# A two-block transformer on one core: several waits of TensorE moved, and a tail by token halves

### What is the reference?

```python
proj = h @ w_in
sc_b, sc_c, sc_v, sc_z, ssd_z, ssd_xbc, ssd_dt, mq, mz = _split(proj, EVEN_SPLITS)
y_a = sc_b * causal_depthwise_conv(sc_c * sc_v, sc_conv_w)
y_a = y_a * jax.nn.silu(sc_z)
xbc = jax.nn.silu(causal_depthwise_conv(ssd_xbc, ssd_conv_w) + ssd_conv_b)
xs, bm, cm = _split(xbc, (SSD_WIDTH, SSD_GROUPS * SSD_STATE, SSD_GROUPS * SSD_STATE))
...
dt = jax.nn.softplus(ssd_dt.astype(jnp.float32) + ssd_dt_bias.astype(jnp.float32))
a = -jnp.exp(ssd_a_log.astype(jnp.float32))
y_b = ssd_chunked(xs, dt, a, bm, cm) + xs * ssd_d.astype(jnp.float32)[:, None]
y_b = y_b.reshape(b_, l_, SSD_WIDTH) * jax.nn.silu(ssd_z.astype(jnp.float32))
y_b = y_b.reshape(b_, l_, SSD_GROUPS, SSD_WIDTH // SSD_GROUPS)
y_b = y_b * lax.rsqrt(jnp.mean(y_b * y_b, axis=-1, keepdims=True) + EPS)
y_b = (y_b.reshape(b_, l_, SSD_WIDTH) * ssd_norm_w.astype(jnp.float32)).astype(x.dtype)
y_m = memory_attention(mq, mem_n, w_mk, w_mv) * jax.nn.silu(mz)
return x + jnp.concatenate([y_a, y_b, y_m], axis=-1) @ w_out
```

### What does the change do?

- The opening: the loads of the memory tiles, of the columns of x and of the tiles of x wait for units used by TensorE, and ScalarE's and VectorE's pieces for them stand at later units. ScalarE does a one-column copy ahead of its first wait.
- The time-step product has the 32 weight columns (as a 128-column slice) as the loaded operand and 256 tokens moving; the 32 x 256 sum is transposed back, and the steps after it stand two units later.
- The transposes of each state-space group's result stand in the next group's units (for the last, in `eout`'s), through the PSUM bank `ps_y`. The loops over groups are written out.
- The first load of the short convolution's operands stands behind the last group's state product.
- The last four units of `oout` are multiplied for the first 128 tokens and then for the others. The final norm is done for each half, with the gain multiplied in ahead, the scaling shared by VectorE and ScalarE, and the stores (by SyncE) by half and block. Three zero units at the stream's end are gone.

```diff
+        out_v = halves(io["out"])
+        for t in range(TH):
+            for b in (0, 2, 1, 3):
+                s_ = fin_ready if b < 2 else fin_act
+                sp.wait_ge(s_, 2 * t + b % 2 + 1)
+                sp.dma_start(out_v[:, t, b * NBW:(b + 1) * NBW], res[:, b, t, :]).then_inc(fin_out, 16)
+        sp.wait_ge(fin_out, 16 * 8)
...
-        pool.wait_ge(raw_landed[0], 16)
         for b in range(2):
-            load_tile(mem_v, At(b), b % 2, [])
+            load_tile(mem_v, At(b), b % 2, [(unit_used, RING + 3 + b)])
...
+        norm(0)
         for n in range(4):
+            pool.wait_ge(unit_used, RING + 12 + n)
             if n:
                 pool.wait_ge(x_in, 16 * n)
             if n == 3:
                 pool.wait_ge(turn_lo, 2 * TURN["mem"] + 2 + 2)
             pool.dma_start(x_c[n][:, :, :], io["x_cols"][:, 4 * n:4 * n + 4, :]).then_inc(x_in, 16)
-        norm(0)
         for b in range(2):
             load_tile(x_v, At(b), b, [(squared, b + 3)])
...
+            if last:
+                pool.wait_ge(s_y, 4)
+                all_stored(STORED["sc"] + 2)
+                load_short(0)
...
-        for j in range(2):
-            if j:
-                pool.wait_ge(c_ut, 2 * j)
-                pool.wait_ge(c_wt, 2 * j)
-            else:
-                pool.wait_ge(turn_lo, 2 * TURN["x4"] + 2)
...
+        def last_units(u, src, chunk, bank):
+
+            for n in range(SPLIT_T):
+                pe.wait_ge(lo_ready, u + n + 1 + RING)
+            for t in range(TH):
+                out = acc[2 * bank + t][:, :]
+                for n in range(SPLIT_T):
+                    for c in range(UCH):
+                        w = slice(c * NBW, (c + 1) * NBW)
+                        s = (u + n) % RING
+                        k = (chunk + UCH * n) % 20 + c
+                        a_hi = src[0][:, k, t * P:(t + 1) * P]
+                        a_lo = src[1][:, k, t * P:(t + 1) * P]
+                        nc.tensor.matmul(out, a_hi, w_hi[:, s, w], start=False, stop=False)
+                        nc.tensor.matmul(out, a_hi, w_lo[:, s, w], start=False, stop=False)
+                        mm = nc.tensor.matmul(out, a_lo, w_hi[:, s, w], start=False,
+                                              stop=n == SPLIT_T - 1 and c == UCH - 1)
+                mm.then_inc(unit_used, SPLIT_T // TH)
...
-        for t in range(TH):
-            for c in range(16):
-                w = slice(32 * c, 32 * c + 32)
-                a_hi, a_lo = (x3_t[x][:, c, t * P:(t + 1) * P] for x in range(2))
-                out = ps_y[:, 32 * t:32 * t + 32]
-                nc.tensor.matmul(out, a_hi, w_hi[:, u.slot, w], start=c == 0, stop=False)
-                nc.tensor.matmul(out, a_hi, w_lo[:, u.slot, w], start=False, stop=False)
-                mm = nc.tensor.matmul(out, a_lo, w_hi[:, u.slot, w], start=False, stop=c == 15)
+        for c in range(16):
+            w = slice(32 * c, 32 * c + P)
+            x_hi, x_lo = (x3_t[x][:, c, :] for x in range(2))
+            out = ps_y[:, 0:TOK]
+            nc.tensor.matmul(out, w_hi[:, u.slot, w], x_hi, start=c == 0, stop=False)
+            nc.tensor.matmul(out, w_lo[:, u.slot, w], x_hi, start=False, stop=False)
+            mm = nc.tensor.matmul(out, w_hi[:, u.slot, w], x_lo, start=False, stop=c == 15)
         mm.then_inc(unit_used, 1)
...
+            if p == 1:
+                pe.wait_ge(dt_v, 1)
+                for t in range(TH):
+                    mm = nc.tensor.transpose(ps_y[:, TOK + 32 * t:TOK + 32 * t + 32], dt_t[:, t * P:(t + 1) * P],
+                                             ident[0:32, 0:32])
+                mm.then_inc(pe_once, 1)
...
+                pe.wait_ge(turn_lo, 2 * (TURN["sy"] + g) + 2)
                 nc.tensor.matmul(ps_y[:, :], cv[:, 5, P:TOK], st[:, :], start=True, stop=True).then_inc(s_y, 1)
-            if p == 15:
-                turn_tile(At(TURN["sy"], i, 1), yb, s_tile, n.times(1, 1))
-
-        with pe.Fori(0, 4) as i:
-            pair_of("sc", 0, i, 1, 8, x3_t, 0, lambda p: ssd(p, i))
+
+        def turn_group(p, n):
+
+            for h in range(2):
+                if p == 2 + 2 * h:
+                    pe.wait_ge(s_tile, n + 1)
+                    pe.wait_ge(turn_lo, 2 * (TURN["sy"] + n) + h + 2)
+                    for c in range(2):
+                        for t in range(TH):
+                            at = (2 * h + c) * P
+                            mm = nc.tensor.transpose(ps_y[:, (c * TH + t) * P:(c * TH + t + 1) * P],
+                                                     yb[:, t, at:at + P], ident[:, :])
+                    mm.then_inc(turned, 1)
+
+        def sc_beside(p, g):
+            ssd(p, g)
+            if g:
+                turn_group(p, g - 1)
+
+        for g in range(4):
+            pair_of("sc", 2 * g, 0, 0, 8, x3_t, 0, lambda p: sc_beside(p, g))
...
+            turn_group(q, 3)
...
-            for k in range(10):
+            for k in range(10 if b < 3 else 10 - SPLIT_T):
...
+        last_units(U0["oout"] + 40 - SPLIT_T, o_t, 16 + UCH * (10 - SPLIT_T), (B0["oout"] + 3) % 2)
...
-            if (b, k) in ((0, 3), (0, 4), (1, 0), (1, 1)):
-                n = ((0, 3), (0, 4), (1, 0), (1, 1)).index((b, k))
+            if (b, k) in ((0, 6), (0, 7), (1, 2), (1, 3)):
+                n = ((0, 6), (0, 7), (1, 2), (1, 3)).index((b, k))
                 act.wait_ge(xin_landed[n % 2], 16 * (n // 2 + 1))
                 square(xin[n % 2], 0, At(n), n or None)
-            if (b, k) == (1, 4):
+            if (b, k) == (1, 6):
                 mem_out(0)
-            if b in (1, 2) and k % 2 == 1:
-                x_high(4 * (b - 1) + k // 2)
-            if (b, k) in ((2, 2), (2, 4), (3, 2), (3, 4)):
-                n = ((2, 2), (2, 4), (3, 2), (3, 4)).index((b, k))
+            if b == 2:
+                x_high(k)
+            if (b, k) in ((2, 6), (2, 7), (3, 3), (3, 4)):
+                n = ((2, 6), (2, 7), (3, 3), (3, 4)).index((b, k))
                 act.wait_ge(xin_landed[n % 2], 16 * (LOADED["x"] + n // 2 + 1))
                 square(xin[n % 2], 8, At(n), 4 + n)
 
+        act.wait_ge(ones_ready, 1)
+        nc.scalar.activation(junk[:, 0:1], ones[:, 0:1], ACT.Copy).then_inc(act_once, 1)
...
+        def weighted(b, k):
+
+            if k == 6:
+                dve.wait_ge(squared, 29 + b)
+                if b == 0:
+                    dve.wait_ge(late_in, 48)
+                nc.vector.tensor_tensor(res[:, b, :, :], res[:, b, :, :],
+                                        fin[:, b * NBW:(b + 1) * NBW].unsqueeze(1).to_broadcast([P, TH, NBW]),
+                                        ALU.mult).then_inc(fin_mul, 1)
...
+        for t in range(TH):
+            summed(At(U0["oout"] + 37 + 2 * t))
+            oout_add(3, t).then_inc(sums_out, 1)
+            dve.wait_ge(squared, 32 + t)
+            nc.vector.tensor_reduce(total[:, 14 + t:15 + t], stat[:, 4 * t:4 * t + 4], AX.X, ALU.add)\
+                .then_inc(sum_ready, 1)
+            dve.wait_ge(sum_ready, 8 + t)
+            nc.vector.tensor_scalar(mean[:, 14 + t:15 + t], total[:, 14 + t:15 + t], 1.0 / D, EPS,
+                                    ALU.mult, ALU.add).then_inc(mean_ready, 1)
+            nc.vector.tensor_tensor(res[:, 3, t, :], res[:, 3, t, :], fin[:, 3 * NBW:4 * NBW], ALU.mult)\
+                .then_inc(fin_mul, 1)
+            dve.wait_ge(rstd_ready, 8 + t)
+            dve.wait_ge(fin_mul, 2)
+            for b in range(2):
+                nc.vector.tensor_scalar(res[:, b, t, :], res[:, b, t, :], rstd[:, 14 + t:15 + t], None, ALU.mult)\
+                    .then_inc(fin_ready, 1)
```

More of the change, by code:

```diff
@@ L55 @@
     _b += _nb
-N_UNITS = _u + LEAD
+N_UNITS = _u
+SPLIT_T = 4
 class At:
@@ L442, in _ @@
         pool.wait_ge(e_built, 3)
-        pool.dma_start(d_e[:, 0:H3], e_rows[:, :]).then_inc(e_out, 16)
-        pool.wait_ge(e_out, 16)
+        pool.dma_start(d_e[:, 0:H3], e_rows[:, :]).then_inc(bias_in, 16)
+        pool.wait_ge(bias_in, 16)
         pool.dma_start(bass.AP(d_skew.tensor, 0, [[8 * 4 * P + 1, P], [4 * P, 8], [1, H3]]),
-                       bass.AP(d_e.tensor, 0, [[0, P], [4 * P, 8], [1, H3]])).then_inc(skewed, 16)
-        pool.wait_ge(skewed, 16)
+                       bass.AP(d_e.tensor, 0, [[0, P], [4 * P, 8], [1, H3]])).then_inc(bias_in, 16)
+        pool.wait_ge(bias_in, 32)
         pool.dma_start(bias[:, :, 0:P], d_skew[:, :, TOK - 1:H3 - 1]).then_inc(bias_in, 16)
         pool.dma_start(bias[:, :, P:H3], d_skew[:, :, P - 1:H3 - 1]).then_inc(bias_in, 16)
-        pool.wait_ge(bias_in, 32)
+        pool.wait_ge(bias_in, 64)
         pool.memset(bias[0:CHUNK, :, CHUNK:P], NEG).then_inc(bias_ready, 1)
@@ L596, in _, with load_short @@
         all_stored(STORED["l2"] + 6)
+        def load_short(j):
+            for t in range(TH):
+                pool.dma_start(sc_in[:, t, :, :].rearrange("p a n -> p (a n)"),
```

(171 more changed lines are left out.)

48 lines of the change are left out of this document (25 added, 23 removed).

### What did one profiled run look like?

How to read it: one execution, slowest core, us unless ns; L and a number is a source line. 1 busy time by engine, 2 the same in 40 slices (tenths; PEclk the granted TensorE clock), 3 DMA queues, 4 the chain that set the end, 5 groups by cost and what they waited for, 6 DMA issues and landing times. The chain is left out here.

```text
span 2775.2 us, 36799 instructions
## 1 busy us (share of the span) xinstructions
PE 2712.0 (98%) x12515; PEld 2256.4 (81%) x12515; DVE 1529.3 (55%) x1865; ACT 1348.5 (49%) x1775; POOL 199.4 (7%) x285
## 2 busy tenths in 40 slices
PE   8999999999999999999999999999998999999997
PEld 6788888888888888888888878888777889788886
DVE  5444455656555555554444644436776755556754
ACT  6444455654444444444444544434554445555543
POOL 2100011100000000000000001001100000121100
PEclk9999999999999999999999999999999999999998
DMA  8766666676655565556666766647656666675564
GB/s 310 268 217 217 214 228 210 197 235 216 224 197 189 182 196 187 188 192 207 218 197 216 237 207 206 218 160 242 202 193 203 233 214 213 224 268 191 175 214 157
DMA packets 161355, 586.94 MB, mean 211 GB/s; under 512 B 18928, under 2 KB 18976, under 8 KB 160496
## 3 DMA queue, kind: packets, MB, share of 16 engines
q1 hardware_dynamic: 133488, 485.55, 53.3%
q0 software_dynamic: 27776, 100.15, 10.9%
HBM read 543.63 MB, written 43.56 MB: 212 GB/s over the span
## 5 line engine op out<-in xcount | busy, mean ns | idle before, releaser
L1617 DVE TENSOR_TENSOR w_lo<-raw,w_hi 128x1024 fp32r<-128x1024 f32 x922 | 1124.0, 1224 | 979.9 <-ACT w_hi L1158 973.1
L1158 ACT ACTIVATE w_hi<-raw 128x1024 fp32r<-128x1024 f32 x922 | 968.5, 1059 | 929.6 <-PE acc L703 884.7
L701 PE MATMUL acc<-w_hi,x_t_hi 128*128 128x512 f32 (+1 forms) x2400 | 955.7, 398 | 1.0 <-DVE w_lo L1617 0.9
L703 PE MATMUL acc<-w_hi,x_t_lo 128*128 128x512 f32 (+1 forms) x2400 | 935.8, 390 | 0.0
L702 PE MATMUL acc<-w_lo,x_t_hi 128*128 128x512 f32 (+1 forms) x2400 | 934.6, 389 | 0.0
L703 PEld LDWEIGHTS acc<-w_hi,x_t_lo 128*128 128x128 f32 x2400 | 451.9, 188 | 93.8
L701 PEld LDWEIGHTS acc<-w_hi,x_t_hi 128*128 128x128 f32 x2400 | 452.7, 189 | 92.6 <-DVE w_lo L1617 3.2
L702 PEld LDWEIGHTS acc<-w_lo,x_t_hi 128*128 128x128 f32 x2400 | 452.9, 189 | 90.4 <-issue 1.9
L701 PE MATMUL acc<-w_hi,ff_t_hi 128*128 128x512 f32 x352 | 137.3, 390 | 0.0
L703 PE MATMUL acc<-w_hi,ff_t_lo 128*128 128x512 f32 x352 | 137.0, 389 | 0.0
L702 PE MATMUL acc<-w_lo,ff_t_hi 128*128 128x512 f32 x352 | 136.9, 389 | 0.0
(11 more groups left out here) (371 smaller groups left out, 2627.8 us busy)
## 6 DMA issues: line engine op xcount, KB each, us to landing
raw<-stream SPq DMA_DIRECT2D x922, 512.0 KB, 4.2
d_in<-tile POOLq DMA_DIRECT2D x20, 512.0 KB, 3.6
d_ev<-tile POOLq DMA_DIRECT2D x20, 512.0 KB, 3.7
d_x<-tile POOLq DMA_DIRECT2D x16, 512.0 KB, 4.0
xin<-d_x POOLq DMA_DIRECT2D x16, 512.0 KB, 7.4
qkv<-d_in POOLq DMA_DIRECT2D x32, 192.0 KB, 3.6
xin<-x POOLq DMA_DIRECT2D x8, 512.0 KB, 7.6
gates<-d_in POOLq DMA_DIRECT2D x8, 512.0 KB, 5.6
```

Of the source, the lines that this page charges most:

```text
L701: nc.tensor.matmul(out, a_hi, w_hi[:, s, w], start=first and c == 0, stop=False)
L703: mm = nc.tensor.matmul(out, a_lo, w_hi[:, s, w], start=False, stop=last and c == UCH - 1)
L1158: nc.scalar.activation(w_hi[:, u.slot, :], raw[:, u.slot, :], ACT.Copy).then_inc(hi_ready, 1)
L1617: nc.vector.tensor_tensor(w_lo[:, s, :], raw[:, s, :], w_hi[:, s, :].bitcast(F32), ALU.subtract).then_inc(lo_ready, 1)
```

### How fast was the old version?

| | before |
|---|---|
| median of 3 runs | 2774.18 us (2772.35 to 2777.26) |
| the profiled execution: its time, its span | 2776.7 us, 2775.2 us |
| TensorE (PE) busy | 2712.0 us, 98% of the span |
| VectorE (DVE) busy | 1529.3 us, 55% |
| ScalarE (ACT) busy | 1348.5 us, 49% |
| mean granted TensorE clock | 0.989 of full |
| a unit's high part on ScalarE (line 1158), mean of 922 | 1059 ns |
| a unit's low part on VectorE (line 1617), mean of 922 | 1224 ns |

### What did the forecast say?

The prediction took the tensor engine as the bound, busy 2712.0 of 2775.2 us. Gains of 8 + 7 + 8.5 + 9.5 + 3.5 = 36.5 us, less 3.5 us for new waits, gave 2741 us, range 2731 to 2755.

### Faster or slower?

Change in run time: -0.41%.

| | before | after |
|---|---|---|
| median | 2774.18 us (2771.87 to 2777.26, 5 runs) | 2761.68 us (2760.88 to 2764.4, 5 runs) |
| span of the profiled execution | 2775.2 us | 2762.6 us |
| TensorE busy | 2712.0 us | 2699.0 us |
| mean granted TensorE clock | 0.989 | 0.992 |

The ratio is 0.9959, 95% interval 0.9946 to 0.9971: faster by 0.4%, 12.5 us, where 33 us were forecast.

What follows compares the result with a forecast made beforehand.

Steps and rivals of the forecast that it cites:

- 3.5 us held back for new waits: Whole kernel: an allowance of 3.5 us for new waits, taken off the 36.5 us sum of the five gains.
- the opening's stall: Opening, 80 to 100 us: weights came late, 36 matmuls missing; spacing the loads of memory and x gains all 8 us.
- The turns: Turn of each state-space group: waits of 8.9 us in four; moved to where data is ready, 8.5 us gained.
- slower case: VectorE, nearly full beside the groups, delivers weight tiles late, and paced loads make the opening wait for x: 2785 us; slower 0.015.
- The time-step product: Time-step product: half as many matmuls at the same spacing, about 7.5 us instead of 15; 7 us less after two transposes.
- The convolution's operands: Short convolution: one 8.5 us wait for operands, moved to where data is ready; 9.5 us gained with the low clock behind.
- The tail: Kernel's end: token halves and scaling on two engines save 6 us, less about 2.6 us new wait; net 3.5 us.
- new wait for the last weight tile: Tail: last four weight tiles must be split before the first of these matmuls; about 2.6 us of new wait.

### Why was the prediction wrong?

The forecast was 2741 us (2731 to 2755), 33 us less than before, as the sum of five gains less 3.5 us held back for new waits. The direction was right and the size was not: 12.5 us came.

**The step that failed: the forecast took the opening's stall for weights that come late among the other loads, and counted all 8 us of it as won by spacing those loads.** The main cause of the small gain is that the opening lost 12.5 us instead (its next stage, `win`, began at 121.5 us, not 109.0). TensorE waited for the low part of a weight tile, VectorE for the high part, and ScalarE, which makes the high part and works in program order, stood for a tile buffer whose store GpSimd had not issued: 12.4 us before, 23.9 us after. The store stands in GpSimd's queue behind a chain of dependent transfers for the attention bias, each awaited before the next. The paced loads, and the memory norm's power put ahead of some of them, stand ahead of the chain, so the new opening pushed chain and store back, the store from 87.0 to 98.4 us. With the chain moved behind the stores and the norm, and the rest of the change kept, the kernel took 2737.9 us; with the old opening put back alone 2752.75 us. In the kernel before, the first two stores moved ahead of the chain gave 10.75 us with no pacing at all. The forecast named the last link of the wait and never asked what the link before it waited for, nor who issues it. ScalarE's waits of the opening in the kernel before show it in one row: 12.4 us for a store to land. The Trainium skill (DMA: Bandwidth & Descriptors, Two DMAs through the same engine are not ordered) has the issuing engine wait on the first transfer's semaphore before it issues one that reads its result; the chain does so, and the changed kernel's trace shows the price on a shared queue: 9.4, 11.1 and 6.2 us in which GpSimd issued nothing.

**The turns (the transposes of each state-space group's result): 8.5 us expected, none came.** The old wait for the normed result (8.9 us in four) went, and a new one of 10.2 us in three came: the second half of a turn uses the same PSUM bank, so it waits for VectorE's low part of the first half, which stood behind three units' convolution taps. The four groups took 228.4 us against 227.9. With the turns at units 5 and 8 instead of 2 and 4 the groups took 217.9 us and the kernel 2751.74 us, 9.9 less. The forecast had this hazard, VectorE nearly full beside the groups, in its slower case and gave it almost no weight; but the wait came from the order within VectorE, not from lack of room: with the turns moved it did the same work in the groups (172.0 us busy of 217.9) and the wait was gone.

**The time-step product: 7 us expected, 11.1 came** (the stretch from it to the first group, 61.4 us before and 50.3 after). Right in mechanism, small in size. 96 matmuls of 32 columns in 15.5 us became 48 of 256 columns in 5.7 us at full clock. The forecast kept the old mean spacing of 156 ns, which had the low clock in it; the new one is 5.70 / 48 = 119 ns. In the old product the matmuls followed each other every 111 ns at full clock, up to 1841.1 us, and every 213 ns at half clock from there on. Two windows of the kernel before, one on each side:

```profile
1840.00:1841.00 1.00, 1.00 (x11) 1.00 (x11) 0.00 (x0) 0.00 (x0) 0.00 (x0) 1.00 0.90 193
```

```profile
1842.00:1843.00 1.00, 1.00 (x6) 1.00 (x6) 0.00 (x0) 0.00 (x0) 0.00 (x0) 0.50 0.64 262
```

The clock fell while TensorE and its weight loads were busy without a gap. At full clock the 96 would have taken 96 x 0.111 = 10.7 us, so the low clock cost 4.8 us within the product; it also ran on behind it (0.50 from 1853 to 1854 us, 1.00 at 1855), and that went too. The Trainium skill (TensorE: Matmul & The Clock Gate, LDWEIGHTS) has a weight load's time follow the columns loaded; 107 ns for 128 is an estimate by its formula. The trace agrees at full clock (111 ns a load, back to back), and not at half clock, where it was 213 ns. With 128 columns loaded in both forms, it was the number of loads that fell.

**The convolution's operands: 9.5 us expected, 8.0 came** over the whole `eout` stretch. TensorE's wait for them fell from 8.5 to 1.8 us, with the last group's turn now in the same stretch, and the half clock behind it went too (0.50 from 2145 to 2150 us before, 1.00 after).

**The tail: 3.5 us expected, 5.0 came** from the latent's stage to the end. The new wait for the last weight tile was 2.56 us against an estimated 2.6. What was mis-sized is the other side: from the last matmul's end to the kernel's end it took 18.6 us before (2756.62 to 2775.2) and 8.7 after (2753.88 to 2762.6), 9.9 us less where 6 were counted. The forecast named no saving in the stores; with eight small ones from SyncE in place of four from GpSimd, 4.5 us passed between the last scaling and the end, against 9.3 before. Which of the two did it, the size or the issuing engine, no run separates. A low clock behind the new wait took some 1.6 us back: the mean clock was 0.72 in the first 6 us of the first half's 24 matmuls. VectorE's tail after the change, the second half:

```profile
2753.91 0.69 DVE L2420 TENSOR_TENSOR res<-acc,xin 128x512 f32<-128x512 f32 x1 [1.59 <-PE acc L731]
...
2756.79 0.88 DVE L2444 TENSOR_SCALAR res<-res,rstd 128x512 f32<-128x512 f32 x2 [0.45 <-POOL rstd L693]
```

From the add's start to the last scaling's start are 2.9 us; of the half's four blocks two are scaled in 0.9 us here and the other two in 1.3 us on ScalarE beside it, where one engine took 5.4 us for the eight of both halves.

So three terms came in near or above their size (24.1 us where 20 were counted), one came to nothing, and one changed its sign. The 3.5 us held back for new waits were far too few against 20.5 us of the opening and 8.5 to 9 us of the turns.

### What carries over to other kernels?

Follow a wait back until a link has no reason but its place in a queue: "TensorE waits for weights" was ScalarE waiting for a buffer, which was a store not yet issued, which was an engine's program order. In a queue that also issues transfers, put a chain of awaited transfers behind all that other engines need soon, and ask of any delay placed ahead of it what stands behind. After curing such a wait look at the trace again before judging the theory by the total: the next item of the same queue may take over, as x's norm did here for 13.6 us when only the first two stores were moved ahead of the chain (2752.9 us, not the 2737.9 us with the whole chain moved). And place a piece of work in an in-order engine where that engine has caught up, not only where its data are ready.

### What was not expected of the hardware?

Ahead of the last four units TensorE waits 2.6 us for a weight tile, in the changed kernel and in every variant of it, and this one wait had two outcomes. In the changed kernel TensorE resumed at 2741.1 us at full clock, and the granted clock was 0.68 from 2742 to 2743, 0.50 (1.2 GHz) for the next two microseconds and 1.00 again from 2746. With the old opening put back, with the turns at units 5 and 8 and with the whole chain moved it fell too (0.67 to 0.72 over the first 5 to 6 us). In the run in which only the first two stores were moved ahead of the bias's chain, the same wait in the same instructions left the clock at 1.00. The windows of the 6 us behind the wait, the changed kernel first:

```profile
2741.00:2747.00 6.00, 5.91 (x19) 4.73 (x20) 0.00 (x0) 0.00 (x0) 0.00 (x0) 0.72 0.00 0
```

```profile
2728.00:2734.00 6.00, 5.87 (x26) 4.92 (x27) 0.07 (x1) 0.00 (x0) 0.00 (x0) 1.00 0.00 0
```

19 matmuls against 26 in the same time: 7 at 0.227 us (2.72 us for a unit of 12) are 1.6 us, the price of one such fall. What decided between the two, these runs don't show.
